# Reordering the seams of a 1,024-token diffusion layer on eight cores: load queue, weight sums, token norms, plain turns

## What was changed

Six things. (1) The eight x tiles are scaled by VectorE in place, and TensorE turns them plainly, not by a product with a scaled diagonal. The products of the second modulation (`ada_mm(0, k)`) move behind the first operand's product; the first operand no longer waits for the context tiles; `d_f` is made right after the x tiles, in the buffer of the second raw weights, whose load comes later. (2) On SyncE's queue, loads of `w_ffn1_out` and of the `g` units are interleaved; `g_load(0)` to `g_load(5)` come before the vectors and halves. (3) The first weight differences (`wr[:, 1] = wr[:, 3] - wr[:, 1]`) are made in the second half of the context pass. (4) Norm, split and scaling of tokens 4 to 7 are interleaved otherwise with the `c12` sums and the strips. (5) The context split moves from GpSimd to VectorE, behind the tokens. (6) Fourier tiles 4 to 7 run before strips 2 to 5 of q, not before 2, 4, 6 and after 7; the order of raw strip buffers is a table.

```diff
-T_AT = {3: 0, 1: 5, 5: 18, 4: 30}
+T_AT = {3: -11, 1: 3, 5: 18, 4: 30}
...
-        d_f = at("d_f", piece(7), [P, 4, NT])
+        d_f = at("d_f", RAW + 8192, [P, 4, NT])
...
-            return min(end, E2 + (2 if s == 7 else 0)) if f == NF - 1 else end
+            return min(end, E2 + max(0, s - 4)) if f == NF - 1 else end
...
-            raw_load(1)
             sp.dma_start(mask_f[:, :, :], T["masks"]).then_inc(const_in, 16)
             sp.dma_start(dc[:, :], T["dc"]).then_inc(const_in, 16)
             sp.dma_start(sink_r[:, :], T["attn_sink"].partition_broadcast(P)).then_inc(const_in, 16)
+            sp.wait_ge(op_lo, 4 * S3 + 4)
+            raw_load(1)
...
-            sp.wait_ge(used, BLOCKS * (NF - 1) + 4)
-            for n in range(4):
+            sp.wait_ge(used, BLOCKS * (NF - 1) + 3)
+            for n in range(2):
                 w_load(n)
             sp.wait_ge(lo_set, BLOCKS * (NF - 1))
             sp.wait_ge(g_saved[0], 32 * STEPS)
             g_load(0)
-            for n in range(4, STEPS):
+            for n in range(2, 5):
+                w_load(n)
+            sp.wait_ge(used, BLOCKS * (NF - 1) + 4)
+            for n in range(5, 8):
                 w_load(n)
             g_load(1)
+            for n in range(8, STEPS):
+                w_load(n)
             sp.wait_ge(used, BLOCKS * (NF - 1) + 7)
-            for n in range(STEPS, STEPS + 4):
-                w_load(n)
+            w_load(STEPS)
+            w_load(STEPS + 1)
             g_save(NF - 1)
+            g_load(2)
+            w_load(STEPS + 2)
+            w_load(STEPS + 3)
             for n in range(1, 4):
                 sum_save(STEPS - 1, n)
-            for n in range(STEPS + 4, 2 * STEPS):
+            g_load(3)
+            for n in range(STEPS + 4, STEPS + 8):
+                w_load(n)
+            g_load(4)
+            for n in range(STEPS + 8, 2 * STEPS):
                 w_load(n)
             sp.wait_ge(used, E2)
             sp.wait_ge(xc_out, 16)
             sp.dma_start(x_ctx[:, :, :].rearrange("p k n -> p (k n)"), xc_scr).then_inc(xc_out, 16)
+            sp.wait_ge(g_saved[1], 48 * STEPS)
+            g_load(5)
...
-                if p == 2:
+                if p == 4:
                     sp.wait_ge(used, END2)
-                if p == 4:
+                if p == 6:
...
-                        if plain:
+                        if plain or n < NB:
                             mm = pe.transpose(out, x_in[:, t, kk * P:(kk + 1) * P], ident[:, :])
...
+            turn_in(NB)
             ada_turn(1)
-            for n in range(NB, NKT + 2):
+            for n in range(NB + 1, NKT + 2):
                 turn_in(n)
-            pe.wait_ge(mod_set, 1)
-            for k in range(KD):
-                ada_mm(0, k)
-            ada_turn(0)
...
                 if f == 0:
+                    for k in range(KD):
+                        ada_mm(0, k)
+                    ada_turn(0)
...
                 if k == 0:
                     pe.wait_ge(z_mul, 6)
+                if 2 <= k < 6:
+                    tile_dft(k + 2)
                 if k % 2 == 0:
-                    if k > 0:
-                        tile_dft(3 + k // 2)
                     pe.wait_ge(near_lo, k // 2 + 1)
                 rows_times(ST_Q + k, 4, Hh[:, k, OWN], Hl[:, k, OWN], k == 0, k == KD - 1)
 
 
-            tile_dft(NB - 1)
...
-            tile_stat(0)
-            for n in range(NB):
+            for n in range(0, NKT, 2):
+                tile_stat(n)
                 tile_stat(n + 1)
-                turned_even(n)
-            tile_stat(NKT - 1)
+                if n < NB:
+                    turned_even(n)
+                    turned_even(n + 1)
...
-            for n in range(NB, NKT + 2):
-                turned_even(n)
-            act.wait_ge(x_even, NKT + 2)
-            act.wait_ge(x_turned, 2 * NKT + 4)
+            turned_even(NB)
+            turned_even(NB + 1)
+            act.wait_ge(x_even, NB)
             act.wait_ge(gain_set, 1)
             for k in range(4):
                 op_high(A11, k, xf[0][0][:, k, :], gained(k))
-            act.wait_ge(x_odd, NKT + 2)
+            turned_even(NKT)
+            turned_even(NKT + 1)
+            act.wait_ge(x_odd, NB)
+            act.wait_ge(x_turned, 2 * NKT + 4)
+            blocks_to(1)
             for k in range(4):
                 act.activation(s1_f[:, k, :], xf[1][1][:, k, :], ACT.Copy, scale=gained(4 + k)).then_inc(a22_f, 1)
             blocks_to(2)
...
-            act.wait_ge(used, END2)
+            tok_norm(4)
+            tok_high(3)
+            tok_norm(5)
+            tok_high(4)
+            tok_norm(6)
+            hi_to(3)
+            tok_high(5)
+            tok_norm(7)
+            hi_to(5)
+            tok_high(6)
+            hi_to(6)
+            tok_high(7)
+            act.wait_ge(sum_out, 8)
+            act.activation(x_own[:, :], acc[:, 1, :], ACT.Copy)
+            hi_to(7)
             act.wait_ge(c_set, KD + 1)
             act.activation(Ch[:, :, :], x_ctx[:, :, :], ACT.Copy).then_inc(c_hi, 1)
-            tok_high(3)
-            hi_to(3)
-            for n in range(4, NB):
-                tok_norm(n)
-                tok_high(n)
-                hi_to(n)
-            act.wait_ge(sum_out, 8)
-            act.activation(x_own[:, :], acc[:, 1, :], ACT.Copy)
-            hi_to(8)
+            hi_to(9)
             for z in range(2):
 
                 act.wait_ge(spec_set, 2 * z + 2)
                 act.activation(specH[:, 4 * z:4 * z + 4, :], spec[:, 4 * z:4 * z + 4, :], ACT.Copy).then_inc(spec_hi, 1)
-                hi_to(9 + z)
+                hi_to(10 + z)
...
+                if t < NB:
+                    dve.tensor_scalar(x_in[:, t, :], x_in[:, t, :], rinv[:, t:t + 1], None, ALU.mult).then_inc(dg_set, 1)
+                else:
+                    dve.tensor_scalar(dg[:, t, :], ident[:, :], rinv[:, t:t + 1], None, ALU.mult).then_inc(dg_set, 1)
...
+            for k in range(4):
+                dve.wait_ge(x_even, NB)
+                dve.tensor_tensor(d_f[:, k, :], xf[0][0][:, k, :], xf[0][1][:, k, :], ALU.subtract).then_inc(sum_f, 1)
+            tile_diag(NB)
...
+            turned_odd(NKT)
+            turned_odd(NKT + 1)
+            blocks_to(1)
...
-                dve.tensor_tensor(d_f[:, k, :], xf[0][0][:, k, :], xf[0][1][:, k, :], ALU.subtract).then_inc(sum_f, 1)
...
+                if m >= NF and m % 2 == 0:
+                    j = (m - NF) // 2
+                    dve.tensor_tensor(wr[:, 1, j, :], wr[:, 3, j, :], wr[:, 1, j, :], ALU.subtract).then_inc(t_made, 1)
...
-                if n < STEPS:
-                    dve.tensor_tensor(wr[:, 1, n, :], wr[:, 3, n, :], wr[:, 1, n, :], ALU.subtract).then_inc(t_made, 1)
...
-            for n in range(2):
-                c12_mul(n)
             tok_low(2)
+            c12_mul(0)
+            c12_add(0)
+            c12_mul(1)
+            c12_add(1)
+            tok_scale(4)
+            c12_mul(2)
+            c12_add(2)
             tok_low(3)
-            c12_add(0)
-            c12_add(1)
-            c12_mul(2)
+            c12_mul(3)
+            c12_add(3)
+            tok_scale(5)
+            tok_low(4)
+            tok_scale(6)
             lo_to(3)
-            tok_scale(4)
-            tok_low(4)
-            c12_mul(3)
-            c12_add(2)
-            lo_to(4)
-            tok_scale(5)
             tok_low(5)
-            c12_add(3)
+            tok_scale(7)
             lo_to(5)
-            for n in (6, 7):
-                tok_scale(n)
-                tok_low(n)
-                lo_to(n)
-            lo_to(8)
+            tok_low(6)
+            lo_to(6)
+            tok_low(7)
+            lo_to(7)
+            dve.wait_ge(c_hi, 1)
+            dve.tensor_tensor(Cl[:, :, :], x_ctx[:, :, :], Ch[:, :, :].bitcast(F32), ALU.subtract).then_inc(c_lo, 1)
+            lo_to(9)
             for z in range(2):
 
                 ks = slice(4 * z, 4 * z + 4)
                 ks = slice(4 * z, 4 * z + 4)
                 dve.wait_ge(spec_hi, z + 1)
                 dve.tensor_tensor(specL[:, ks, :], spec[:, ks, :], specH[:, ks, :].bitcast(F32), ALU.subtract).then_inc(spec_lo, 1)
-                lo_to(9 + z)
...
+            lo_to(11)
...
-            pool.wait_ge(c_hi, 1)
-            pool.tensor_tensor(Cl[:, :, :], x_ctx[:, :, :], Ch[:, :, :].bitcast(F32), ALU.subtract).then_inc(c_lo, 1)
```

More of the change, by code:

```diff
@@ L115, with raw_slots @@
 WA_ORDER = [(0, 0), (0, 1), (1, 0), (1, 1), (0, 2), (0, 3), (1, 2), (1, 3)]
-def raw_of(p):
[L120 to L126, removed]
+def raw_slots():
+    early = [0, 1, 0, 1, 2, 3, 4] + [(p - 2) % RAWS for p in range(7, ST_DEEP)]
+    turn = [RAWS + s for s in range(DEEP)] + early[-RAWS:]
+    out = []
+    for p in range(ST_END):
+        slot = early[p] if p < ST_DEEP else turn[(p - ST_DEEP) % len(turn)]
+        earlier = [z for z in range(p) if out[z][0] == slot]
```

(85 more changed lines are left out.)

## What the kernel has to compute

```python
mod_lat = (silu(c) @ w_ada + b_ada).reshape(b, 9, D)
mod_ctx = (silu(c_ctx) @ w_ada + b_ada).reshape(1, 9, D)
x   = macaron_ffn(x,   mod_lat, 0, g_ffn1, w_ffn1_in, w_ffn1_out)   # x + 0.5*gate*swiglu(adaln_norm(x))
ctx = macaron_ffn(ctx, mod_ctx, 0, g_ffn1, w_ffn1_in, w_ffn1_out)
h_lat = adaln_norm(x, g_mix, mod_lat, 3)       # rms_norm * (1 + scale) + shift
h_ctx = adaln_norm(ctx, g_mix, mod_ctx, 3)
k_c, v_c = split(h_ctx @ w_in[:, K_OFF:U_OFF])
q, k, v, u, ga, gf = split_projection(h_lat @ w_in)
a = windowed_attention_with_context(rope(q), rope(k), v, k_c, v_c, sink)
f = real(fft2(u per group))                    # over positions and 128 channels
x = x + mod_lat[5] * ((sigmoid(ga) * (a @ w_a) + sigmoid(gf) * (f @ w_f)) @ w_o)
x = macaron_ffn(x, mod_lat, 6, g_ffn2, w_ffn2_in, w_ffn2_out)
return rms_norm(x, g_final)
```

## Baseline

| | us |
|---|---|
| timed runs (2) | 1322.19 and 1444.90, median 1383.55 |
| the profiled execution | 1319.83 |
| its span, slowest core (core 7) | 1317.4 |
| spans of the eight cores | 1303.3 to 1317.4 |
| TensorE busy | 1212.1 (92%) |
| VectorE busy | 870.8 (66%) |
| ScalarE busy | 566.1 (43%) |
| GpSimd busy | 60.3 (5%) |
| chain that ended last | TensorE 73%, VectorE 11%, transfers 8%, ScalarE 3%, issue 3% |

### Its profile

One profiled execution on the slowest core, in us unless ns is written; L12 is line 12 of the kernel. 1 busy time (PEld: TensorE's weight loads), 2 busy tenths in 40 slices (PEclk: granted clock), 3 DMA queues, 4 the chain that ended last, 5 costly groups with the idle time before them and its releaser, 6 DMA issues.

```text
span 1317.4 us, 16779 instructions; the slowest of 8 cores (1303.3 to 1317.4 us)
## 1 busy us (share of the span) xinstructions
PE 1212.1 (92%) x6418; PEld 1022.5 (78%) x6418; DVE 870.8 (66%) x1270; ACT 566.1 (43%) x896; POOL 60.3 (5%) x37
## 2 busy tenths in 40 slices
PE   5959999999999999999976989999998989978896
PEld 3448888888888888888876978888887977866675
DVE  1595667656766676666453696876666557878676
ACT  4653332323332323233232553434555346667564
POOL 0000000000000000000000021330141000000000
PEclk9979999999999999999987999999999899988899
DMA  8904334433343455444296132444425523479994
GB/s 258 261 0 140 116 104 121 153 91 120 120 136 117 136 161 186 145 152 148 82 312 206 53 100 72 136 136 120 120 88 162 176 80 113 135 218 317 280 315 140
DMA packets 129810, 198.57 MB, mean 151 GB/s; under 512 B 8486, under 2 KB 64932, under 8 KB 129476
## 3 DMA queue, kind: packets, MB, share of 16 engines
q1 hardware_dynamic: 129460, 196.90, 49.0%
q0 software_dynamic: 272, 0.61, 0.2%
HBM read 172.82 MB, written 24.66 MB: 150 GB/s over the span
## 4 chain that ended last, share of the span: by engine, by line
PE 73%; DVE 11%; DMA 8%; ACT 3%; issue 3%; SPq 2%; POOL 0%; DVEq 0%; ACTq 0%; POOLq 0%
PE ps L735 22%; PE ps L736 22%; PE ps L737 22%; DMA strip<-in_w_ffn_out_dram 4%; DVE wlo L1887 2%; PE ps L731 2%; DMA late_w<-in_w_ada_dram 1%; DVE wL L1626 1%; DMA g_raw<-gc_scr 1%; PE ps L743 1%; PE ps L799 1%; PE ps L1049 1%; ACT whi L1364 1%; DVE gL L1837 1%; SPq L554 1%
## 5 line engine op out<-in xcount | busy, mean ns | idle before, releaser
L735 PE MATMUL ps<-opH,wH 128*128 128x512 f32 x616 | 246.6, 400 | 9.2 <-issue 7.9
L737 PE MATMUL ps<-opH,wL 128*128 128x512 f32 x616 | 244.6, 397 | 0.0
L736 PE MATMUL ps<-opL,wH 128*128 128x512 f32 x616 | 244.6, 397 | 0.0
L1887 DVE TENSOR_TENSOR wlo<-strip,whi 128x1024 fp32r<-128x1024 f32 x118 | 143.4, 1239 | 39.2 <-ACT whi L1364 38.7
L1364 ACT ACTIVATE whi<-strip 128x1024 fp32r<-128x1024 f32 x118 | 123.6, 1057 | 59.4 <-PE ps L737 24.6
L735 PEld LDWEIGHTS ps<-opH,wH 128*128 128x128 f32 x616 | 116.8, 190 | 35.0 <-issue 8.7
L737 PEld LDWEIGHTS ps<-opH,wL 128*128 128x128 f32 x616 | 116.7, 189 | 28.1
L1230 ACT ACTIVATE wH<-wr 128x512 fp32r<-128x512 f32 x121 | 75.3, 630 | 143.9 <-PE ps L737 125.9
L736 PEld LDWEIGHTS ps<-opL,wH 128*128 128x128 f32 x616 | 116.9, 190 | 24.4
L1626 DVE TENSOR_TENSOR wL<-wr,wH 128x512 fp32r<-128x512 f32 x121 | 87.7, 731 | 67.5 <-ACT wH L1230 66.5
L735 PE MATMUL ps<-wH,gH 128*128 128x512 f32 x308 | 121.8, 396 | 3.7 <-DVE wL L1626 3.7
(11 more groups left out here) (319 smaller groups left out, 2333.1 us busy)
## 6 DMA issues: line engine op xcount, KB each, us to landing
late_w<-in_w_ada_dram SPq DMA_DIRECT2D x112, 256.0 KB, 4.5
strip<-in_w_ffn_in_dram SPq DMA_DIRECT2D x44, 512.0 KB, 14.1
g_raw<-g_scr SPq DMA_DIRECT2D x35, 512.0 KB, 3.7
strip<-in_w_in_dram SPq DMA_DIRECT2D x32, 512.0 KB, 4.9
ra<-in_w_ffn_in_dram SPq DMA_DIRECT2D x22, 512.0 KB, 5.5
ru<-in_w_ffn_in_dram SPq DMA_DIRECT2D x22, 512.0 KB, 7.2
g_scr<-gs SPq DMA_DIRECT2D x44, 256.0 KB, 6.6
wr<-in_w_ffn_out_dram SPq DMA_DIRECT2D x22, 512.0 KB, 12.6
```

Source lines behind the costliest of these rows:

```text
L735: pe.matmul(out, lh, rh, start=start, stop=False, skip_group_check=shared)
L736: pe.matmul(out, lh, rl, start=False, stop=False, skip_group_check=shared)
L737: return pe.matmul(out, ll, rh, start=False, stop=stop, skip_group_check=shared)
L1887: dve.tensor_tensor(slo[split_of(p)[0]][:, :], strip[raw_of(p)[0]][:, :], shi[split_of(p)[0]][:, :].bitcast(F32), ALU.subtract).then_inc(s ...
```

## Expected

TensorE, busy 92% of the span, was taken as the bound. Gains of 10, 14, 5 and 5 us sum to 34, less 3 for new waits: from 1319.8 to 1289 us, range 1275 to 1305.

## Timing with the edit

Run time went down by 2.3%.

| | before | after |
|---|---|---|
| median of the timed runs, us | 1321.82 (10 runs) | 1287.38 (11 runs) |
| ratio after / before | | 0.9766, 95% interval 0.9725 to 0.9806 |
| the profiled execution, us | 1319.83 | 1301.91 |
| its span, slowest core, us | 1317.4 (core 7) | 1299.4 (core 2) |

The kernel is 34 us faster by the medians and 31 us by the ratio, which compares means without the one run of each kernel above 1400 us, while in three of the ten other executions of the kernel after, as in the profiled one, two neighbouring cores are granted a lower clock for a stretch. The change is far outside the noise, but the interval reaches past 0.98, so whether it is more than 2% is not settled.

The account below looks back on a forecast made before the run.

Parts of the forecast that it names:

- Context pass: Middle of the pass: the third g unit, issued ahead of most weights, ends most of TensorE's 12.8 us wait; 14 us.
- The fear that the weights would then come late: Context pass: second half's weights, behind the g units, arrive late and TensorE stops as long; 1325 us, slower given 0.03.
- Behind the context pass: Stretch after the pass: eleven subtractions of 0.6 us leave a full VectorE, where TensorE waits 3.7 us; 5 us.
- First seam: Kernel's start: cheaper turns, d_f off VectorE's chain, first operand not waiting for context tiles; 10 us, less than the full shift.
- 3 us for new waits: Whole kernel, no place named: 3 us taken off the summed gain of 34 us for new waits.
- Last seam: Around 1022 us: Fourier tiles ahead of three q strips cover the spectrum's split, context split adds 2.4 us to VectorE; 5 us.
- Tail: Attention to the last feed-forward product: the prediction counted no gain there.

## Afterwards

### Why the prediction was right in the sum, and where its terms were off

The kernel went from 1321.8 to 1287.4 us; 1289 with 1275 to 1305 was forecast. The cause is the one that was named: TensorE does the same products, and idle stretches in front of it, with the half clock behind them, are gone from four places. The largest is the middle of the context pass, where TensorE stood 12.7 to 15.6 us for one late load. By stages, on the median of six cores of the profile, the four give 5.9, 16.6, 3.3 and 9.9 us, and 1.9 us come from the rest.

- **Context pass, forecast 14, measured 16.6 us: the largest part.** The third unit of gated inputs stood on SyncE's queue behind all 22 weight loads, was issued 20.5 us into the pass on core 7, landed 14.59 us after its issue, and TensorE stopped for 12.7 to 15.6 us. Now it is issued at the start of the pass. The forecast said that it moves ahead of most of the weights; it moves ahead of 9 of the 22, and that was enough. With the new order of the loads, the earlier filling of the ring of split blocks and one changed wait of ScalarE's put into the kernel before and nothing else, the time fell from 1319.8 to 1304.8 us, and the context pass with its wait went from 89.9 to 73.3 us, just what the whole change has. The fear that the weights would then come late did not come true in the pass. Of the 16.6 us, 13.5 are the stop (median of the six cores) and 0.6 a shorter wait ahead of the pass; the remaining 2.5 fit the half clock that followed the stop.
- **Behind the context pass, forecast 5, measured 3.3 us.** Eleven subtractions left a full VectorE, and the 3.7 us stop went with them: with the subtractions alone put back it returned on every core and the seven passes took 226.0 instead of 223.1 us. The term was mis-sized because the stop was not removed but replaced: TensorE now waits 2.3 us there for ScalarE's copy of a bank. That saves 1.4 us, and the half clock on only three of the six cores: cores 0, 4 and 6 keep full clock behind the 2.3 us and gain 3.8 to 4.7 us in the seven passes; cores 1, 5 and 7 fall to a mean of 0.57 to 0.63 for the next 4 us and gain 1.3 to 3.0.
- **First seam, forecast 10, measured 5.9 us.** The early part came: plain turns cost 1.97 us a pair for 3.77, the first modulation vector is turned 5.0 us earlier on core 7, and the product that waits for ScalarE starts 7.6 us earlier. How these 7.6 us divide between the turns, the operand `d_f` and the first operand's shorter wait, no experiment isolates. Two things took the rest. The products of the second modulation were put behind the first operand's, and on core 0 they start when they did before (49.83 us, 49.58 before), where VectorE then waits 1.8 us for them; put ahead again, they let the product that waits for ScalarE start another 2.7 us earlier. And the queue part of the change let ScalarE reach for the context pass's first weights before they had landed: it sat 5.38 us in front of them on core 7, VectorE behind it, and the turning of the modulation vectors stopped for 0.5 to 4.2 us. With the old filling of the ring that stop was gone on all cores. The forecast took off 3 us for new waits without knowing where they would be; this one was about 2 us net. The stage's own size is not sharper than a few us: in four runs with the same order up to there it ends at 656.5 to 661.0 us, so 2.6 to 7.1 us earlier than before.
- **Last seam, forecast 5, measured 9.9 us: half of it was missed.** Its two effects were both named and undersized. The kernel before stopped 5.3 us in front of the spectrum's products on every core, of which the forecast had the 3.6 us that fell into one window, and 2.4 us behind the split that took 3.91 us, which it did not count; after, TensorE waits 0.9 us there. With the Fourier tiles alone put back, 7.0 us returned: a 4.2 us stop for the spectrum's split and the half clock behind it. The context split was counted as 2.4 us more on VectorE; it was a gain. With it alone back on GpSimd the seam took 3.9 us more, as two splits on VectorE then needed 5.93 us instead of 2.35. The forecast had the row that shows this, 3.91 us for a split that otherwise takes 1.28, and did not carry it into the sum. The two sizes overlap, and what the new order of norms and splits adds by itself was not tested.
- **Tail, forecast 0, measured 1.9 us.** No experiment isolates this; the same stretch took 264.8 to 268.2 us in the experiments with a clock like this one's, and none of them touches it, so the 1.9 us are within what it varies by.

The stages add up to 37.6 us, where 31 were forecast and the medians of the whole kernel give 34.4. The terms that were too large (5.8 us together) and those that were too small (7.5 us) nearly cancel; the 3 us for new waits were taken off on top, though these waits are already in the measured stages, and the tail gave 1.9. The kernel's time then fell by less than the stages, as it is that of the slowest core, and in three of ten executions two cores with a lower clock set it: the seven others have a median of 1285.1 us. And the sum started from 1319.8 us, where the median before is 1321.8. That all this comes out 2 us from the measured time was luck, not reading.

The Trainium skill, "SBUF — State Buffer", section "Who interferes with whom", says that a VectorE instruction with two inputs in SBUF contends with a GpSimd instruction that reads SBUF, and calls the port pair that they share an exclusive lock. The trace agrees: with the context split back on GpSimd, that split ends at 973.45 + 4.62 = 978.07 us on core 0; VectorE's first split began at 974.35 and took 4.80 us, so it ended 1.08 us after GpSimd's, about its 1.2 us alone.

### What to carry to other kernels

When a busy engine stops behind a transfer, look at the position of that transfer in its queue before its size: issuing the loads of the context pass in the order in which they are needed was worth 15 of 34 us, with no product changed. Count a stop with the half clock that may follow it, and look at what the next wait at the same place would be, as the gain ends there. When a queue is reordered, look also at what now reaches its wait too early: ScalarE's early wait for a weight block held up VectorE and TensorE behind it. An instruction moved off a loaded VectorE to GpSimd may cost more there than it frees; price both placements from a row in which the two ran side by side.

### What the runs showed of the hardware

- **The length of a stop doesn't tell alone what clock follows it.** The same 2.3 us stop of the whole change, in front of the same product in the same execution, left TensorE at 1.00 (2.4 GHz) on cores 0, 4 and 6, while cores 1, 5 and 7 had a mean of 0.57 to 0.63 over the next 4 us, so mostly 1.2 GHz. The 2.4 us stop in the last seam of the kernel before kept 1.00 on cores 1, 3 and 4 and gave 0.57 to 0.61 on the other five. The 3.7 to 3.8 us stop, back when the subtractions were put back, was followed by 0.50 to 0.62 on all eight cores. Core 0, then core 7, both after the change (the stop ends at 761.03 and at 770.58 us):

```profile
760.00:765.00 5.00, 3.96 (x18) 3.31 (x19) 3.71 (x5) 2.98 (x6) 0.00 (x0) 1.00 0.53 141
765.00:770.00 5.00, 5.00 (x24) 4.14 (x23) 3.71 (x6) 2.02 (x3) 0.00 (x0) 1.00 0.17 68
```

```profile
765.00:770.00 5.00, 3.28 (x15) 2.39 (x13) 4.13 (x6) 3.21 (x5) 0.00 (x0) 1.00 0.42 111
770.00:775.00 5.00, 4.42 (x13) 3.51 (x14) 3.04 (x4) 1.89 (x4) 0.00 (x0) 0.66 0.52 165
```

- **A third clock level on two cores.** In the profiled run after the change, cores 2 and 3 have neither 1.2 nor 2.4 GHz for about 125 us behind the first seam, with TensorE busy all the time, while the other six cores are at 1.00. Core 2, windows:

```profile
90.00:100.00 10.00, 10.00 (x46) 8.59 (x45) 2.68 (x4) 4.84 (x9) 0.00 (x0) 0.81 0.71 193
...
190.00:200.00 10.00, 10.00 (x45) 8.58 (x45) 5.33 (x10) 2.07 (x5) 0.00 (x0) 0.81 0.06 21
...
220.00:230.00 10.00, 10.00 (x55) 8.59 (x54) 3.93 (x8) 1.91 (x4) 0.00 (x0) 1.00 0.04 15
```

The columns end in the granted clock (0.81), the transfer share and GB/s. The first layer's columns ended at 683.4 us on core 2 and at 653.7 to 654.6 us on cores 0, 4 and 6. The Trainium skill, "TensorE: Matmul & The Clock Gate", section "Seeing it yourself", tells of a limiter that holds the clock at 13/16 (0.8125) when three cores of a die run dense matmuls, for the whole die. The level agrees; that it takes the die, and for as long as the load lasts, does not: two of the four cores had it here, and it ended under the same load. What sets it off was not found. The kernel before also had cores, mostly in pairs, at a mean of 0.93 on one chip; which levels made up that mean is not known, but a lowered clock on pairs of cores does not hang on the change.
